# Gate-branch sums of squares from 16-bit block products, value rows loaded in two transfers, and the first up-projection weights fetched during attention

### Which function is being tuned?

```python
h = rms_norm(x, norm_mix_g)
proj = h @ w_in                       # q (8 heads x 64), k, v (2 heads x 64), u (512)
attn = window_attention(rope(q), rope(k), v, sink)        # 128-token blocks, +-128 tokens
ys = s5_bidirectional(u, ...)                             # (tokens, 512)
ys = gelu(ys)
ys = ys * sigmoid(ys @ w_glu)
mixed = concat([rms_norm(attn, norm_attn_g), rms_norm(ys, norm_ssm_g)])
x = x + mixed @ w_out
h = rms_norm(x, norm_ffn_g)
up = depthwise_conv(h @ w_up)                             # 2 * 2816 columns, width 3
x = x + (silu(gate) * val) @ w_down
return rms_norm(x, norm_final_g)
```

### What was edited?

Three edits and what they carry with them. In the diff `pe`, `v`, `a`, `g` and `s` are the lists of TensorE, VectorE, ScalarE, GpSimd and SyncE.

1. The 32-bit squares are gone. TensorE multiplies each 128-token block of `ys2` with itself, all 16-bit, over the four channel pieces; the diagonal of the 128x128 product holds the sums of squares of the 128 tokens. VectorE multiplies the product by the identity and adds up each row into a new row `B_SQS` of `bst`. This takes a PSUM bank for each tile, freed by VectorE.
2. The value rows come in two loads, blocks 0 to 11 right behind the loads of `kT`, and blocks 12 to 17 where the single load stood. `scores(0, 0)` waits for the queries and keys alone, `values(0)` for the first load and `values(11)` for the second.
3. `load_up(0)` and `load_up(1)` are called by GpSimd after the last gate matmul, ahead of the stores of `x1`.

```diff
-    sqs = mx.alloc("sqs", [128, 4, 512], F32)
+    diag = mx.pair("diag", [128, 4, 128], F32)
...
         def scores(n, kb):
             if n == 0 and kb == 0:
-                pe.wait_ge(qkv_in, 16 * 21)
+                pe.wait_ge(qk_in, 16 * 20)
...
         def values(n):
             blocks = [kb for kb in (n - 1, n, n + 1) if kb >= 0]
+            if n == 0:
+                pe.wait_ge(vaug_in, 16)
+            if n + 1 == 12:
+                pe.wait_ge(vaug_late, 16)
...
         def squares_summed(t):
-            pe.wait_ge(act_done, act_at("sqs", t, 3))
-            if t == 0:
-                place["ssq"] = q_bank("act", "rs")[:, 0:17]
+            pd = place["ssq", t] = q_bank("dve", "ssq", t)
+            pe.wait_ge(dve_done, dve_at("ys2", t, 3))
             for b in range(4 if t < 4 else 1):
+                block = slice(512 * t + 128 * b, 512 * t + 128 * b + 128)
                 for k in range(4):
-                    ins = pe.matmul(place["ssq"][:, 4 * t + b:4 * t + b + 1], sqs[:, k, b * 128:(b + 1) * 128], onec[:, 0:1],
-                                    start=(k == 0), stop=(k == 3))
+                    ins = pe.matmul(pd[:, 128 * b:128 * b + 128], ys2[:, k, block], ys2[:, k, block], start=(k == 0), stop=(k == 3))
             ins.then_inc(pe_done, pe_up("ssq", t))
...
+        def squares_summed(t):
+            v.wait_ge(pe_done, pe_at("ssq", t))
+            if t >= 2:
+                after("ssq", t - 2)
+            nb = 4 if t < 4 else 1
+            for b in range(nb):
+                n = 4 * t + b
+                v.scalar_tensor_tensor(out=diag[t % 2][:, b, :], in0=place["ssq", t][:, 128 * b:128 * b + 128], scalar=1.0,
+                                       in1=ident_f[:], op0=MUL, op1=MUL, accum_out=bst[:, B_SQS, n:n + 1]).then_inc(
+                    dve_done, dve_up(*(("ssq", t) if b == nb - 1 else ("ssq_b", n))))
...
         for t in range(5):
             gated(t)
+            if t:
+                squares_summed(t - 1)
             if t == 1:
                 v.wait_ge(wst_late, 16)
                 ...
+        squares_summed(4)
...
         for t in range(5):
             sigmoid(t)
-            if t:
-                squared(t - 1)
-        squared(4)
-        a.wait_ge(pe_done, pe_at("ssq", 4))
-        act(bst[:, B_LNA, :], place["ssq"], AF.Ln, "ln_s", scale=1.0 / 512, bias=epsc[:, 0:1])
+        a.wait_ge(dve_done, dve_at("ssq", 4))
+        act(bst[:, B_LNA, :], bst[:, B_SQS, :], AF.Ln, "ln_s", scale=1.0 / 512, bias=epsc[:, 0:1])
...
+        g.wait_ge(pe_done, pe_at("z", 4, 3))
+        load_up(0)
+        load_up(1)
+        for n in range(17):
+            g.wait_ge(dve_done, dve_at("x1", n, 1))
+            g.dma_start(out=x1_d[n * 128:(n + 1) * 128, :], in_=x1[n % 3][:]).then_inc(x1_out[n % 3], 16)
...
         for i in range(3):
             g.wait_ge(x1_out[i], 16 * len(range(i, 17, 3)))
-        load_up(0)
...
-                if t == 1 and p % 2 == 0 and p + 2 < NPAIR:
-                    if p:
-                        g.wait_ge(pe_done, pe_at("up", p - 1, NT - 1, 1))
+                if t == 1 and p and p % 2 == 0 and p + 2 < NPAIR:
+                    g.wait_ge(pe_done, pe_at("up", p - 1, NT - 1, 1))
                     load_up(p // 2 + 1)
...
...
+                s.dma_start(out=vaug[:, 0:12, :, :].rearrange("p t g d -> p t (g d)"), in_=vs_d[:, 0:12, :]).then_inc(vaug_in, 16)
...
         s.wait_ge(pe_done, pe_at("y", 3, 7))
-        s.dma_start(out=vaug[:].rearrange("p t g d -> p t (g d)"), in_=vs_d[:, 0:18, :]).then_inc(qkv_in, 16)
+        s.dma_start(out=vaug[:, 12:18, :, :].rearrange("p t g d -> p t (g d)"), in_=vs_d[:, 12:18, :]).then_inc(vaug_late, 16)
```

More of the change, by code:

```diff
@@ L257, in build_once @@
     sig = mx.pair("sig", [128, 512], F32, 4)
-    sqs = mx.alloc("sqs", [128, 4, 512], F32)
+    diag = mx.pair("diag", [128, 4, 128], F32)
     PT = [mx.pair(f"PT{h}_", [128, 2, 512], BF16, 3) for h in range(2)]
     rden = mx.pair("rden", [128, 8], F32)
-    bst = mx.alloc("bst", [128, 8, 17], F32)
-    B_RS, B_HLS, B_SQA, B_LNA, B_RSA, B_SQF, B_LNF, B_RSF = range(8)
+    bst = mx.alloc("bst", [128, 9, 17], F32)
+    B_RS, B_HLS, B_SQA, B_LNA, B_RSA, B_SQF, B_LNF, B_RSF, B_SQS = range(9)
     mx = Area(nc, 53.5, 87.5)
@@ L312, in build_once @@
     v_out = [semaphore(f"v_out{i}") for i in range(2)]
-    qkv_in = semaphore("qkv_in")
+    qk_in = semaphore("qk_in")
+    vaug_in = semaphore("vaug_in")
+    vaug_late = semaphore("vaug_late")
     xc_in = [semaphore(f"xc_in{i}") for i in range(3)]
@@ L1311, in sigmoid @@
                 act(sig[co][:, 0:8 * w], place["z", t, co][:, 0:8 * w], AF.Sigmoid, "sig", t, co)
-        def squared(t):
-            w = min(64, NO - 64 * t)
-            if t:
[L1316 to L1319, removed]
         def mixed_transposed(n):
@@ L1456, in gpsimd_program @@
         g.memset(h2T[:, :, 0:2], 0.0).then_inc(pool_done, pool_up("h2T0"))
-        for n in range(17):
-            g.wait_ge(dve_done, dve_at("x1", n, 1))
-            g.dma_start(out=x1_d[n * 128:(n + 1) * 128, :], in_=x1[n % 3][:]).then_inc(x1_out[n % 3], 16)
         def load_up(pp):
@@ L1568, in sync_program @@
                     at, j = 64 * (h // 4), h % 4
-                    s.dma_start(out=qT[at:at + 16, j, :], in_=qs_d[16 * h:16 * h + 16, 0:T_EXT]).then_inc(qkv_in, 16)
-                    s.dma_start(out=qT[at + 16:at + 64, j, :], in_=qs_d[128 + 48 * h:176 + 48 * h, 0:T_EXT]).then_inc(qkv_in, 16)
+                    s.dma_start(out=qT[at:at + 16, j, :], in_=qs_d[16 * h:16 * h + 16, 0:T_EXT]).then_inc(qk_in, 16)
+                    s.dma_start(out=qT[at + 16:at + 64, j, :], in_=qs_d[128 + 48 * h:176 + 48 * h, 0:T_EXT]).then_inc(qk_in, 16)
                 s.wait_ge(pe_done, pe_at("y", 2, 7))
                 for h in range(2):
-                    s.dma_start(out=kT[64 * h:64 * h + 16, :], in_=ks_d[16 * h:16 * h + 16, 0:T_RP]).then_inc(qkv_in, 16)
-                    s.dma_start(out=kT[64 * h + 16:64 * h + 64, :], in_=ks_d[32 + 48 * h:80 + 48 * h, 0:T_RP]).then_inc(qkv_in, 16)
+                    s.dma_start(out=kT[64 * h:64 * h + 16, :], in_=ks_d[16 * h:16 * h + 16, 0:T_RP]).then_inc(qk_in, 16)
+                    s.dma_start(out=kT[64 * h + 16:64 * h + 64, :], in_=ks_d[32 + 48 * h:80 + 48 * h, 0:T_RP]).then_inc(qk_in, 16)
+                s.dma_start(out=vaug[:, 0:12, :, :].rearrange("p t g d -> p t (g d)"), in_=vs_d[:, 0:12, :]).then_inc(vaug_in, 16)
                 s.wait_ge(dve_done, dve_at("M", 3, 1))
```

### Where does the old version spend its time?

One profiled execution on the slowest core, in us unless ns is written; L12 is line 12 of the kernel. 1 busy time (PEld: TensorE's weight loads), 2 busy tenths in 40 slices (PEclk: granted clock), 3 DMA queues, 4 the chain that ended last, 5 costly groups with the idle time before them and its releaser, 6 DMA issues.

```text
span 1154.2 us, 18255 instructions; the slowest of 8 cores (1146.2 to 1154.2 us)
## 1 busy us (share of the span) xinstructions
PE 910.4 (79%) x5916; PEld 524.2 (45%) x5962; DVE 764.7 (66%) x1214; ACT 555.2 (48%) x957; POOL 196.3 (17%) x208
## 2 busy tenths in 40 slices
PE   0488876356765975767777679999999999799997
PEld 0244443255654753553333335555555555344443
DVE  4467766969969613227777649999999999223333
ACT  3354455554637213336677646666666666111111
POOL 0000010100102002000000024444444443100000
PEclk9989998655655556659899979999999999899999
DMA  7634435621634684013334254444444440333333
GB/s 192 199 102 139 137 109 171 106 23 45 99 73 59 121 177 107 0 56 110 110 115 142 92 68 60 57 56 56 55 56 56 55 56 1 74 107 112 110 110 110
DMA packets 70285, 106.22 MB, mean 92 GB/s; under 512 B 10064, under 2 KB 50128, under 8 KB 70192
## 3 DMA queue, kind: packets, MB, share of 16 engines
q1 hardware_dynamic: 39536, 73.71, 24.6%
q0 software_dynamic: 30656, 31.34, 14.9%
HBM read 94.40 MB, written 29.50 MB: 107 GB/s over the span
## 4 chain that ended last, share of the span: by engine, by line
PE 62%; ACT 13%; DVE 9%; issue 7%; DMA 5%; SPq 1%; POOL 1%; ACTq 0%; DVEq 0%; POOLq 0%
PE wide L668 25%; PE wide L680 13%; PE wide L522 4%; PE wide L392 4%; PE wide L600 2%; ACT PT L1128 2%; PE wide L620 2%; PE wide L403 2%; DVE x1t L708 2%; ACT hb L1128 2%; PE wide L590 2%; DVE cv L708 1%; PE psb L353 1%; ACT h2b L1128 1%; DMA xt<-x 1%
## 5 line engine op out<-in xcount | busy, mean ns | idle before, releaser
L668 PE MATMUL wide<-h2T,wub 128*128 128x412 bf16 (+1 forms) x1760 | 310.0, 339 | 8.1 <-DMA wub<-w_up 8.1
L708 DVE SCALAR_TENSOR_TENSOR cv<-wide,cw,cv 128x410 f32<-128x410 f32 (+1 forms) x440 | 282.3, 644 | 39.2 <-ACT cv L1128 14.9
L668 PEld LDWEIGHTS wide<-h2T,wub 128*128 128x128 bf16 x1760 | 171.2, 97 | 146.8 <-issue 10.6
L1128 ACT ACTIVATE cv<-wide,cb,cw 128x410 f32<-128x410 f32 (+1 forms) x220 | 152.2, 692 | 117.6 <-PE wide L668 117.5
L1489 POOL TENSOR_TENSOR actT<-cv,cv 128x410 bf16<-128x410 f32 (+1 forms) x110 | 116.0, 1055 | 175.5 <-ACT cv L1128 156.3
L680 PE MATMUL wide<-wdn,actT 128*128 128x512 bf16 x564 | 131.9, 386 | 4.6 <-POOL actT L1489 4.0
L702 DVE TENSOR_TENSOR x<-wide,x1r 128x512 f32<-128x512 f32 x32 | 22.1, 692 | 109.5 <-DMA x1r<-x_scr 69.5
L680 PEld LDWEIGHTS wide<-wdn,actT 128*128 128x128 bf16 x576 | 57.1, 99 | 74.5 <-issue 8.8
L392 PE MATMUL wide<-hT,w_in_bf 128*128 128x512 bf16 x248 | 64.3, 404 | 7.8 <-DVE rta L702 3.6
L522 PE MATMUL wide<-Pr,Wc 64*128 64x136 bf16 x512 | 60.9, 306 | 0.0
L353 PE MATMUL psb<-ident,hb 128*128 128x128 bf16 x256 | 22.0, 238 | 48.7 <-DVE hb L705 39.1
(11 more groups left out here) (172 smaller groups left out, 1384.1 us busy)
## 6 DMA issues: line engine op xcount, KB each, us to landing
xt<-x SPq DMA_DIRECT2D x32, 512.0 KB, 6.8
wub<-w_up POOLq DMA_DIRECT2D x22, 512.0 KB, 8.5
xc<-x SPq DMA_DIRECT2D x17, 512.0 KB, 4.5
x_scr<-x1t POOLq DMA_DIRECT2D x17, 512.0 KB, 5.3
x1r<-x_scr SPq DMA_DIRECT2D x16, 512.0 KB, 4.1
y<-yo SPq DMA_DIRECT2D x16, 512.0 KB, 2.9
wst<-w_in SPq DMA_DIRECT2D x8, 640.0 KB, 10.2
wdn<-w_down POOLq DMA_DIRECT2D x18, 256.0 KB, 6.3
```

Of the source, the lines that this page charges most:

```text
L668: ins = pe.matmul(pf[:, 0:n + 2], wub[(p // 2) % 2 * 2 + gv][:, k, p % 2 * 128:p % 2 * 128 + 128], h2T[:, k, 1 + t0:3 + t0 + n], start=(k ...
L708: v.scalar_tensor_tensor(out=out, in0=a, scalar=s, in1=b, op0=op0, op1=op1).then_inc(dve_done, dve_up(*key))
L1128: a.activation(out=out, in_=in_, func=func, **how).then_inc(act_done, act_up(*key))
```

### How fast was the old version?

| | |
|---|---|
| median of the runs shown | 1157.14 us |
| lowest and highest | 1153.28 and 1191.17 us |
| the profiled execution's own time | 1155.75 us |
| its span, slowest core (core 0) | 1154.2 us |
| spans of the eight cores | 1146.2 to 1154.2 us |
| TensorE busy, over the span | 910.4 us (79%) |
| VectorE busy | 764.7 us (66%) |
| ScalarE busy | 555.2 us (48%) |
| GpSimd busy | 196.3 us (17%) |

### What did the forecast say?

It took stages in sequence as the bound, with 32-bit matmuls (27.9 us) and waits for squares (12.8) in the gates; 38.1 us before the loop plus 6.8 at the FFN, off 1155.75, gave 1111, range 1102 to 1124.

### Did it help?

Run time went down by 3.7%.

The changed kernel takes **1113.64 us** (median of five runs) against 1156.26 us of the kernel before in the same session. The ratio is 0.9629 with a 95% interval of 0.9612 to 0.9645, so it is faster by 3.7%. The forecast was 1111 us. A second measurement, beside the last experiments, gave 1112.33 us and 0.9638 (0.9617 to 0.9658). Two of the five runs, at 1164 and 1226 us, and one of the kernel before, at 1191 us, had the cores of one die at a lower granted clock and are left out of the ratio.

A forecast was written before the change was run, and what follows sets the result against it.

The forecast's parts named there:

- The start of the gates: After the state-space stage: gates wait for the first ysJ cast, not the value rows, and start 4.2 us earlier.
- The cover: Yg stores held back by the early value load, at most 4.7 us, cost nothing thanks to six Yg buffers.
- TensorE's products: Gate stage: a tile's 16-bit squares cost TensorE 1.87 us at the low clock and about half at the high.
- The price of a row sum: Gate stage: each of VectorE's 17 new sums costs 0.37 us with its read, 6.3 us in all.
- The collision with the casts: Gate stage: VectorE's first four products run beside GpSimd's casts and lose 0.13 us each, 0.5 us in all.
- The gate stage as a whole: VectorE bounds the gates, from 439.1 to 470.1 us; ScalarE's table load starts at 470.2, 36.8 us earlier.
- The FFN's start: After the attention loop: TensorE waits only for the last h2T copy plus 0.15 us, and starts 6.8 us earlier.
- No reason in it to run otherwise: The attention loop starts 38.1 us earlier and otherwise runs as before.
- TensorE as the bound: Rival in the gate stage: TensorE at the low clock bounds it, 7.3 us more, 1118; chance 0.17.
- the weights in the way: Rival at the loop's entry: four early weight loads take 29 us, xc(0) lands 9.8 us late, 1121; chance 0.10.
- the FFN does start earlier: Answers the rival that another wait ends at the FFN's start, so it starts no earlier, 1118; chance 0.06.
- the loop keeps its turns: Answers the rival that the attention loop falls to the low clock, 5.1 us more a turn, 1198; chance 0.05.

The follow-up runs named there:

- the doubled products: The changed kernel with every product of a block with itself made twice on TensorE: 1113.50 us, ratio 0.9631 to the kernel before.
- edit 3 alone: The kernel before with only the first two pairs of up weights fetched behind the last gate matmul: 1146.15 us, ratio 0.9931.
- the casts' experiment: The changed kernel with the five casts of ysJ moved from GpSimd, two to VectorE and three to ScalarE: 1112.14 us, ratio 0.9615 to the kernel before.

### Why was the prediction right, and which steps were off?

The time was 2.6 us above the forecast of 1111 and inside its range. Its direction, its size and the new bound were right, but several terms were off and cancelled.

- **The start of the gates.** 4.2 us was the forecast for core 0, and on core 0 it is 4.2 (13.16 us from the last `Yg` before, 8.93 after). The mean of the cores is 3.1. The early load did hold back the stores: SyncE waited 3.2 us on core 0 for the first of them; the last one is still issued right behind the last `Yg`. The cover was there.
- **TensorE's products.** 0.9 us a tile was forecast, 0.91 to 1.06 measured at the high clock, and one tile on core 5 at the low clock took 1.86 for the forecast 1.87. As forecast, VectorE covered that tile: it has no gap there.
- **The price of a row sum.** This term of the sum was mis-sized: 0.37 us each, 6.3 in all, measured 0.21 and 3.6. The duration of one (0.29) and of its read (0.10) were met; adding them was the error, since the operations overlap: each starts about 0.2 us after the one before.
- **The collision with the casts.** The other mis-sized term: 0.5 us, taken from the mask's 0.13, measured 1.5. The rule of the Trainium skill, which I had set beside it with up to 2.4 us, describes what happened. The mask had taken 1.12 us on core 5 of the same trace; one row of one core was too thin a base. On core 0 the mask was issued 0.28 us before its cast ended, so its 0.13 us showed what was left of a wait and not its price; on cores 2, 4 and 6 of the same trace it lasted 2.27 to 2.39 us.
- **The gate stage as a whole** was to take 31.1 us to the table load and took 28.8: 2.7 less for the sums, 1.0 more for the collision, and the rest in small terms, such as the last tile's four products in 1.25 us for 1.67. The bank that is freed earlier brought 1.2 for 1.3.
- **The FFN's start**: 6.8 forecast. On the core read the wait was 6.97 us and is 0.46: 6.5 us, as the handover takes 0.5 and not 0.15. Its clock at the start is low as forecast.
- **The early weights** took 20.9 us to land and not 14.6, and that was covered.
- **"No reason in it to run otherwise"**: for the loop this holds in the mean, but not on each core. On core 5 it took 2.9 us more than on the others, 1.7 of them in its last turn at the low clock, and core 5 sets the time.
- **One core for eight.** On core 0 the first `up` matmul came 44.9 us earlier, as the sum said, and its span fell by 45.1. That match is luck: its last `Yg` came 2.1 us later than before, which no term of the sum has, and the gate stage was 2.3 us shorter than the sum's. The time fell by 42.1 between the profiled executions, because the slowest core is another one. The sum also started from the core with the longest gate stage of the kernel before, 63.7 us to the table load against 58.3 to 61.3 on the others. It was made on one core, and the metric is a maximum over eight; that step was missing.

The rivals: TensorE as the bound is excluded by the doubled products, since even with twice the work VectorE stayed the bound on seven cores; the weights in the way by the loop of edit 3 alone; the FFN does start earlier; the loop keeps its turns, except on one core, at its entry and in its last turn.

### What carries over to other kernels?

When a change takes work off one engine's path and gives some of it to another, sum the work of each engine in that stage: the one with the largest sum is the next bound, and it names the next edit (here VectorE: the stage became 2.6 us shorter when its weight scaling went to an idle ScalarE). Then read the stages behind, for the loop gave most of those 2.6 us back. Price a row of small instructions from start to start, and ask what a stage that starts earlier will now run beside. Do the sum on the slowest core, but read the others: a gain that lies before a wait whose length differs from core to core may reach the metric only in part; of the 3 us of edit 2, 0.9 showed, in an interval from none to 2.5. And before an overlap is priced from one row, read that row on every core.

### What did the runs show of the hardware?

- A VectorE product with two SBUF inputs, issued during a GpSimd cast from SBUF, stood until the cast had ended (2.20 us for 1.08), and the next cast took 1.42 us for 1.07. With the casts on VectorE and ScalarE it did not occur. A mask of two 16-bit SBUF tiles, 0.69 us alone, lasted 0.73 to 2.39 us beside such casts, and ended 0.54 us behind the end of one whenever it was issued.
- Row sums out of PSUM, 128 columns, 0.29 us long with a 0.10 us read of the accumulator, follow each other every 0.21 us; made to wait for each other they cost 0.41.
- With the same instructions the clock rose after the first gate matmul sooner on some cores than on others: in the casts' experiment it was 1.00 from 440 us on on core 3, with gates from 435.8, and 0.67 between 444 and 446 on core 0, with gates from 439.4. What decides it is open.
- Two cores of a die ran the first 170 us of the FFN at a granted clock of 0.81 in one execution while the other two had 0.97 to 1.00; a repetition on another chip did not show it, but another kernel on that chip had 0.81 on two cores from 480 to 600 us. What decides it is open.
- The attention loop's last turn took 6.27 us, and 7.96 where the clock fell in it (0.71 in the window); the full turns of the changed kernel stayed at 8.85 us on all cores while low-clock stretches fell on them (core 0: 0.50 from 539 to 542 us, 0.66 from 511 to 516).
